# Sums of squares for four norms: seven tiles added on VectorE, two products on TensorE in place of eight

### What does this kernel compute?

```
def rmsnorm(x, g):
    xf = x.astype(jnp.float32)
    y = xf * lax.rsqrt(jnp.mean(xf * xf, axis=-1, keepdims=True) + EPS)
    return (y * g.astype(jnp.float32)).astype(x.dtype)

def swiglu(h, w_gate, w_up, w_down):
    return (jax.nn.silu(h @ w_gate) * (h @ w_up)) @ w_down

def half_ffn(x, shift, scale, gate, g, w_gate, w_up, w_down):
    h = rmsnorm(x, g) * (1 + scale) + shift
    return x + 0.5 * gate * swiglu(h, w_gate, w_up, w_down)
```

### What was edited?

For norms 1, 3, 4 and 6 (those behind the four down projections) VectorE adds the squares of tiles 0 to 6 into one tile, rs[:, 0, :], in six additions. TensorE then makes two products instead of eight: one of that total, one of the last square. The squares' buffers are released by the additions instead of by the products.

```
+        SUMMED = (1, 3, 4, 6)
+        def stats(n):
+            return sum(1 if i in SUMMED else KD for i in range(n))
+        def lat_sums(n, k):
+            return dve_sums(DEPTH - 1, QUADS) + (KD - 2) * SUMMED.index(n) + k
...
+        def pe_sum_stat(pe, n):
+            pe.wait_ge(vd_done, lat_sums(n, KD - 2))
+            pe.matmul(bank[6][:, 0:S], ones[:, 0, :], rs[:, 0, :], start=True, stop=False)
+            pe.wait_ge(l_sq, 8 * n + KD)
+            pe.matmul(bank[6][:, 0:S], ones[:, 0, :], sqb[:, (KD - 1) % 4, :], start=False, stop=True).then_inc(l_st, 1)
+
+        def dve_lat_sum(dve, n, k):
+            dve.wait_ge(l_sq, 8 * n + k + 1)
+            if k > 1:
+                dve.wait_ge(vd_done, lat_sums(n, k - 1))
+            dve.tensor_tensor(rs[:, 0, :], sqb[:, 0, :] if k == 1 else rs[:, 0, :], sqb[:, k % 4, :], ALU.add).then_inc(vd_done, 1)
...
             if k >= 4:
-                act.wait_ge(l_st, 8 * n + k - 3)
+                act.wait_ge(*((vd_done, lat_sums(n, max(k - 4, 1))) if n in SUMMED else (l_st, stats(n) + k - 3)))
...
         def act_lat_root(act, n):
-            act.wait_ge(l_st, 8 * n + 8)
+            act.wait_ge(l_st, stats(n + 1))
...
-                if n and i == 1:
+                if n in SUMMED and i == 1:
+                    pe_sum_stat(pe, n)
+                elif n and i == 1:
                     pe_lat_stat(pe, n, 7)
...
                 last.then_inc(sp_used, 1)
-                for m in range(KD):
-                    if last_unit(m) + 2 == d:
-                        pe_lat_stat(pe, n + 1, m)
             if F == 3:
-                pe_lat_stat(pe, 6, 7)
+                pe_sum_stat(pe, 6)
...
                 for m in ready:
                     dve_residual(dve, n, m)
+                    if m >= 2:
+                        dve_lat_sum(dve, n + 1, m - 1)
                 if d < (18 if F == 3 else 22):
                     dve_low(dve, s0 + 48 + d)
```

### What did one profiled run look like?

The page is one execution under the profiler, slowest core; times in us unless marked ns, Lnnn a source line. Parts: engine busy times, 40 slices in busy tenths (PEclk is TensorE's granted clock), DMA queues, the critical chain, the costliest instruction groups (busy, mean ns, idle before and its releaser), DMA issues. The chain is left out here.

```text
span 3249.5 us, 43549 instructions
## 1 busy us (share of the span) xinstructions
PE 2965.4 (91%) x15748; PEld 2389.1 (74%) x15748; DVE 2362.0 (73%) x4772; ACT 1013.7 (31%) x2036; POOL 1311.5 (40%) x1213
## 2 busy tenths in 40 slices
PE   8998989887887899989997998959999999999998
PEld 5876656564544587767765776729997999997898
DVE  5776777777886776777778877777754787856574
ACT  2422311111241242221111111135455544445543
POOL 1106776677777211667776777660000010000000
PEclk9999999999998999999998999969999999999999
DMA  9659999999999867999999999987761787851453
GB/s 355 224 199 383 360 409 409 409 409 406 385 391 389 327 235 272 373 385 409 409 409 408 395 409 409 408 330 233 232 227 45 243 284 231 274 170 66 158 185 99
DMA packets 276500, 1003.54 MB, mean 309 GB/s; under 512 B 31952, under 2 KB 32752, under 8 KB 276032
## 3 DMA queue, kind: packets, MB, share of 16 engines
q0 software_dynamic: 173696, 635.85, 50.7%
q1 hardware_dynamic: 100944, 361.15, 31.2%
q10 hardware_dynamic: 1648, 3.78, 0.3%
HBM read 999.57 MB, written 1.05 MB: 308 GB/s over the span
## 5 line engine op out<-in xcount | busy, mean ns | idle before, releaser
L289 PE MATMUL bank<-hT,ring 128*128 128x256 f32 x3744 | 835.4, 381 | 13.4 <-ACT hT L929 9.5
L289 PEld LDWEIGHTS bank<-hT,ring 128*128 128x128 f32 x3744 | 714.2, 191 | 142.8 <-issue 37.9
L415 POOL DMA_INDIRECT gring<-in_expert_u,idx x512 | 658.3, 1286 | 376.0 <-PE bank L585 145.0
L1387 DVE CUSTOM_DVE_ANT_0 gring<-gring,t_tok 128x1024 f32<-128x1024 f32 x512 | 611.8, 1225 | 91.0 <-DMA gring<-in_expert_u,idx 69.0
L585 PE MATMUL bank<-gring,dg 128*128 128x512 f32 x1012 | 517.4, 657 | 135.9 <-DMA gring<-in_expert_v,idx 108.7
L415 POOL DMA_INDIRECT gring<-in_expert_v,idx x512 | 554.8, 1084 | 175.2 <-issue 151.4
L1706 DVE TENSOR_TENSOR wl<-ring,wr 128x1024 fp32r<-128x1024 f32 x309 | 377.4, 1223 | 209.5 <-ACT wr L1701 209.2
L585 PEld LDWEIGHTS bank<-gring,dg 128*128 128x128 f32 x1012 | 205.1, 210 | 383.8 <-issue 354.9
L1367 DVE SCALAR_TENSOR_TENSOR x<-gring,wts,x 128x1024 f32<-128x1024 f32 x259 | 332.5, 1284 | 210.7 <-DMA gring<-in_expert_v,idx 142.4
L1710 PE MATMUL bank<-hr,wr 128*128 128x258 f32 (+1 forms) x1512 | 430.1, 284 | 0.8 <-DVE hT L1691 0.6
L1712 PE MATMUL bank<-hr,wl 128*128 128x258 f32 (+1 forms) x1512 | 426.7, 282 | 0.0
(11 more groups left out here) (330 smaller groups left out, 3673.1 us busy)
## 6 DMA issues: line engine op xcount, KB each, us to landing
ring<-in_stream SPq DMA_DIRECT2D x679, 512.0 KB
lat_ada<-in_ada POOLq DMA_DIRECT2D x66, 512.0 KB, 5.4
t_tok<-in_ada POOLq DMA_DIRECT2D x56, 512.0 KB, 5.4
gring<-in_ada POOLq DMA_DIRECT2D x56, 512.0 KB, 6.1
gring<-in_expert_u,idx POOLq DMA_INDIRECT x512
gring<-in_expert_v,idx POOLq DMA_INDIRECT x512
na_bias_sb<-in_na_bias POOLq DMA_DIRECT2D x1, 4096.0 KB, 15.5
x<-in_x SPq DMA_DIRECT2D x2, 512.0 KB, 4.3
```

Of the source, the lines that this page charges most:

```text
L289: last = pe.matmul(out, w[:, k * P:(k + 1) * P], act_T[:, k, :], start=(k == 0), stop=(k == KD - 1))
L415: pool.indirect_dma_start(out=gring[:, N % GR, :], out_offset=None, in_=table, in_offset=bass.IndirectOffsetOnAxis(ap=idx[:, b, 4 * (Q % 3 ...
L1387: dve.tensor_tensor_reduce(out=rows, in0=rows, in1=t_tok[:, b, :], scale=1.0, scalar=0.0, op0=ALU.mult, op1=ALU.add, accum_out=pre[:, Q % ...
```

### How fast was the old version?

| what | value |
|---|---|
| median of 3 runs | 3260.35 us (3255.09 to 3262.51) |
| the profiled execution's own time | 3251.68 us |
| its span in the trace | 3249.5 us |
| TensorE products busy | 2965.4 us, 91% |
| VectorE busy | 2362.0 us, 73% |
| ScalarE busy | 1013.7 us, 31% |
| products that sum squares (L1642) | x112 instructions |

### What was predicted before the run?

TensorE was taken to set the pace in the down projections: 7.6 us plus 2.5 us saved, together 10.1 us, less 0.4 us exposed at the end, net 9.7 us, giving 3251 us, range 3246 to 3257.

### Did it help?

Change in run time: -0.44%.

The changed kernel took 3245.78 us (median of 7 runs, 3239.53 to 3249.61) beside 3259.00 us before (7 runs, 3254.60 to 3262.51): ratio 0.9956, 95% interval 0.9944 to 0.9969. Later, beside 20 runs of the kernel before (median 3257.41), it took 3245.42 us (9 runs, 3237.18 to 3254.69): ratio 0.9966, interval 0.9952 to 0.9981. It is faster, by 12 to 13 us in the medians. The profiled execution took 3240.94 us, its span is 3239.0 us.

The account below looks back on a forecast made before the run.

Parts of the forecast that it names:

- The main cause of the gain: In the four down projections: TensorE, with 0.0 us idle, sets the pace, so its time comes off one for one.
- The price of one sum: In TensorE's product stream: one sum of squares costs 0.42 us, though its row says 0.59.
- the count of sums that leave the path: Behind the first three projections: seven sums leave TensorE's stream, one is added, six net, 7.6 us; last norm six, 2.5 us.
- in the shadow of the last residual: At the last norm: the seventh sum already ran behind the last residual, so only six leave the stream, 2.5 us.
- What is added: On VectorE: 24 additions of 0.35 to 0.45 us each, unseen by TensorE; only at the very end 0.4 us more.
- The way to slower: In the down projections: additions delay weight subtractions, 24 x 1.23 = 29.5 us of TensorE waits, near 3280 us; chance of slower 0.04.
- the 7 us between three runs of one kernel: Whole kernel: the spread of the before runs, 7 us, stated beside the predicted range.

### Why was the prediction wrong?

**The main cause of the gain is as predicted.** In the four down projections TensorE works without a pause (0.0 us idle) and sets the pace, so taking six products out of each of their streams, 24 in all, shortens those stages. It is shown by putting them back: with six constant products of the same shape in each projection's stream, and the additions on VectorE kept, the kernel took 3258.46 us, 1.0005 (0.9991 to 1.0020) of the kernel before, beside 3245.42 us for the changed kernel in the same comparison. From the first to the last latents' norm the change saves 8.3 us (1035.4 before, 1027.1 after, in the first pair of traces), and no other theory (waits taken off ScalarE's squares) is needed for those.

**The price of one sum held.** What a sum of squares costs TensorE was read as 0.42 us from how far the stream's next products were pushed back, not from the row's 0.59 us; the product put back pushed them by 0.43 us. Of such products the Trainium skill, FP8 and Floating Point Precision, TensorE Precision Notes, says that true FP32 takes four passes through the array. An estimate from that page's four passes, if each takes one clock of 2.4 GHz for each of the 256 columns, is 4 x 256 / 2.4 = 427 ns; the trace agrees with its 0.42 us, which does not show the passes themselves.

**The step that failed is the count of sums that leave the path.** The prediction had seven sums of squares leave TensorE's stream for each of the first three projections and one added, "six net, 18 x 0.42 = 7.6 us". It was five net. The seventh sum stood behind the last weight unit, ahead of the next stage's first products, and TensorE stops in those products for the last tile's high part anyway. When the sum went, the step across this stop grew from 1.56 to 2.00 us, and with that one product put back alone it was 1.55 us and the time from the first latents' norm to the last stayed the same, 1027.2 us beside 1027.1. The prediction saw this for the last norm ("in the shadow of the last residual") and did not ask it of the other three. Mended: three times five sums and once six make 15 x 0.42 + 2.5 = 8.8 us, less 0.3 us at the end: 8.5 us. The traces show 8.3 us. This error alone makes the forecast 1.2 us too low; the measured time was lower still.

**What is added was sized rightly.** An addition on VectorE took 0.41 us (0.35 to 0.45 was estimated), and fell into a wait for ScalarE, which shrank from 1.84 to 1.50 us. Behind the last residual, where two sums run now instead of one, 0.4 us more was forecast and 0.3 measured. By the Trainium skill, VectorE: DVE Perf Modes, section on the TRN2 errata, such an addition of N float32 columns takes (N + 151) / 0.96 ns. For 256 columns an estimate by it is 424 ns; the trace has 415 (2% less), and for the subtractions of 1024 columns 1,223 in the mean beside an estimate of 1,224. The way to slower, in which each addition would make a weight subtraction late by 1.23 us, did not come about: TensorE's idle time in the projections is still 0.0 us.

**Why the time fell below the range is shown only in part.** The predicted 3251 us were 9.7 us less than the median of three earlier runs, 3260.35 us. With seven runs the same kernel's median was 3259.00 and with twenty 3257.41 us, so the base was 1.4 to 2.9 us too high. The first comparison measured 13.2 us less (ratio 0.9944 to 0.9969, some 10 to 18 us), its median 0.2 us under the range's lower end of 3246 us. The second comparison of the same two kernels gave 0.9966 (0.9952 to 0.9981), 6 to 16 us, in which both 8.3 and 9.7 us lie. So some 4 us between the medians and the stretch in which the change acts are not explained by the change. What the traces offer for them is scatter: the part ahead of the latents, with the same program in all, took 2204.9 to 2215.1 us in four traces with the additions and 2207.1 and 2216.8 us in two without, a spread of 12 us. That scatter is the cause of the excess was not shown; the first interval leaves 8.3 us out, and a small systematic share stays open. For such scatter the prediction allowed only the 7 us between three runs of one kernel; that was too narrow for the difference of two kernels whose runs each scatter by 8 to 18 us.

**A possible cost works the other way.** Without the seventh product TensorE stops for 2.00 us instead of 1.56 at the end of each of the first three steps. In three traces with the longer stop the granted clock fell to 0.50 (1.2 GHz) behind four of nine such stops, and a stage with such a fall took up to 1.6 us more (193.90 beside 192.33 us for the same product rows). In three traces with the shorter stop it fell behind none of nine. Six traces do not show that the longer stop is the cause.

**One small term lies ahead of the projections.** The third of the changed stages gained 1.7 us, where the first two gained 2.1 to 2.2. From the norm to the down projection's first product it took 122.71 us, beside 122.27 us before; the projection and the stop behind it took 70.05 beside 72.20 us, the full 2.15 us. Why the products ahead came 0.44 us slower stays open; no wait shows there, and with six products put back these took 122.27 us again.

### What carries over to other kernels?

Price a product inside a full stream by how far it pushes the next ones, and ask of each one that goes whether the engine waits a few products later: a product that stands just ahead of such a wait is free, and taking it out only lengthens the wait. A reduction over tiles by products with ones can be handed to an engine that waits anyway, with the last tile left as its own product, so that the end pays only one short product. Where a gain is a few tenths of a per cent, compare the stretch in which the change acts by fixed marks in two traces, because the rest of the program can scatter by more than the gain.

### What did the runs show of the hardware?

A 256-column float32 product, two rows in the trace, costs a stream of rounded-float32 products 0.42 us, as much as three and a half of those (0.12 us each), though its busy time reads 0.59 us and the next product's reads 0.47. And with an unaltered program, the clock of TensorE fell behind a stop of 2.00 us in one execution and not in another: in slices of 2 us it was granted 0.98, 0.50, 0.66 and 1.00 of full speed, and the stage took 193.90 us instead of 192.33 for the same 1590 rows. So a mean clock of 0.99 over a stage of 190 us was one short fall to 1.2 GHz, and not a slightly slower clock throughout.
